# Experts with several blocks placed by a table between the others, and the slot product moved inside the block

## What was changed

The order of the experts is no longer 0 to 31. Experts 0 and 1, whose weights are partly loaded already, stay first. Each other expert gets a key: experts of one block keep their order, and those of several blocks get keys at equal distances between them (31 divided by their number plus one). The place of an expert is the count of smaller keys, and the table now has four rows: the expert of a block, its number within its expert, the expert at a place, and the blocks ahead of a place. SyncE reads the expert of each load from the table. The rows of `slot_rows` are finished before the gates are computed, not behind them. On TensorE the slot product stands behind the first half of the first weights, and no longer ahead of them; the wait for `expert_picked` is gone.

```diff
+ORDER_AT = MAX_BLOCKS + 2 + NEXP
+OFF_GRID = 0.4717
...
+                ("settled", 32), ("place", 32)]
...
+        def expert_at(place):
+            return sp.value_load(table_i[0:1, bass.ds(ORDER_AT + place, 1)], min_val=0, max_val=NEXP - 1)
+
         with sp.Fori(0, NEXP // 4 - 1) as g:
             for u in range(4 * EXPERT_UNITS):
                 if u % EXPERT_UNITS == 0:
                     blocks = blocks_before(4 * g + (u // EXPERT_UNITS + 1))
                 e, j = divmod(u + SLOTS, EXPERT_UNITS)
+                if j == 0 or u == 0:
+                    expert = expert_at(4 * g + e)
                 sp.wait_ge(unit_used, EXPERT_UNITS * blocks + u % EXPERT_UNITS)
-                sp.dma_start(ring[:, u % SLOTS, :], ins["w_moe"][bass.ds(4 * g + e, 1), j, :, :].rearrange("a p n -> p (a n)")).then_inc(unit_in[u % SLOTS], 16)
+                sp.dma_start(ring[:, u % SLOTS, :], ins["w_moe"][bass.ds(expert, 1), j, :, :].rearrange("a p n -> p (a n)")).then_inc(unit_in[u % SLOTS], 16)
         for u in range(4 * EXPERT_UNITS - SLOTS):
             if u % EXPERT_UNITS == 0:
                 blocks = blocks_before(NEXP - 4 + u // EXPERT_UNITS + 1)
             e, j = divmod(u + SLOTS, EXPERT_UNITS)
+            if j == 0 or u == 0:
+                expert = expert_at(NEXP - 4 + e)
             sp.wait_ge(unit_used, EXPERT_UNITS * blocks + u % EXPERT_UNITS)
-            sp.dma_start(ring[:, u % SLOTS, :], ins["w_moe"][NEXP - 4 + e, j, :, :]).then_inc(unit_in[u % SLOTS], 16)
+            sp.dma_start(ring[:, u % SLOTS, :], ins["w_moe"][bass.ds(expert, 1), j, :, :].rearrange("a p n -> p (a n)")).then_inc(unit_in[u % SLOTS], 16)
...
+        done(X.tensor_tensor(several, n_of, const("settled"), ALU.is_gt))
+        done(X.tensor_tensor_scan(out=cum_several, data0=ones[:, 0:NEXP], data1=several, initial=0.0, op0=ALU.mult, op1=ALU.add))
+        done(X.tensor_scalar(spacing, cum_several[:, NEXP - 1:NEXP], 1.0, 1.0 / (NEXP - 1), ALU.add, ALU.mult))
+        done(X.reciprocal(spacing, spacing))
+        done(X.scalar_tensor_tensor(out=shifted, in0=cum_several, scalar=spacing, in1=const("place"), op0=ALU.mult, op1=ALU.subtract))
+        done(X.tensor_tensor(single_key, const("place"), cum_several, ALU.subtract))
+        done(X.tensor_tensor(shifted, shifted, several, ALU.mult))
+        done(X.tensor_tensor(keys[:, 0, :], shifted, single_key, ALU.add))
+
+        two = [P, 2, NEXP]
+        done(X.tensor_tensor(own, keys, ident[:, 0:NEXP].unsqueeze(1).to_broadcast(two), ALU.mult))
+        done(X.tensor_reduce(key_n, own, AX.X, ALU.add))
+        done(X.tensor_scalar(ahead[:, 0, :], keys[:, 0, :], key_n[:, 0:1], None, ALU.is_lt))
+        done(X.tensor_tensor(ahead[:, 1, :], ahead[:, 0, :], n_of, ALU.mult))
+        done(X.tensor_reduce(place_first, ahead, AX.X, ALU.add))
+
+        place, first_block = place_first[:, 0:1], place_first[:, 1:2]
+        done(X.tensor_tensor(next_first, first_block, key_n[:, 1:2], ALU.add))
+        done(X.tensor_scalar(begun, iota, first_block, None, ALU.is_ge))
+        done(X.scalar_tensor_tensor(out=held, in0=iota, scalar=next_first, in1=begun, op0=ALU.is_lt, op1=ALU.mult))
+        done(X.tensor_scalar(table_rows[:, 2, :], iota, place, const("row"), ALU.is_equal, ALU.mult))
+        done(X.tensor_scalar(table_rows[:, 3, :], iota, place, first_block, ALU.is_equal, ALU.mult))
+        done(X.tensor_scalar(table_rows[:, 0, :], held, const("row"), None, ALU.mult))
+        done(X.scalar_tensor_tensor(out=table_rows[:, 1, :], in0=iota, scalar=first_block, in1=held, op0=ALU.subtract, op1=ALU.mult), diag_ready)
         done(X.tensor_tensor_scan(out=cum_of, data0=ones[:, 0:NEXP], data1=n_of, initial=0.0, op0=ALU.mult, op1=ALU.add))
 
-        done(X.tensor_scalar(passed[:, 0, :], cum_of, const("row"), None, ALU.is_le))
-        done(X.tensor_tensor(passed[:, 1, :], passed[:, 0, :], n_of, ALU.mult))
-        done(X.tensor_reduce(of_block, passed, AX.X, ALU.add))
-        done(X.tensor_scalar(of_block[:, 0:1], of_block[:, 0:1], float(NEXP - 1), None, ALU.min))
-        done(X.tensor_scalar(of_block[:, 1:2], of_block[:, 1:2], const("row"), -float(BLOCK), ALU.subtract, ALU.mult))
-
-        done(X.tensor_tensor(table_rows, ident[:, 0:MAX_BLOCKS].unsqueeze(1).to_broadcast([P, 2, MAX_BLOCKS]),
-                             of_block.unsqueeze(2).to_broadcast([P, 2, MAX_BLOCKS]), ALU.mult), diag_ready)
-
         pick_slots()
 
         aux_filled(dve, "table")
-        table = aux_bank("table")[:, 0:2 * MAX_BLOCKS].rearrange("p (a g) -> p a g", a=2)
-        done(X.tensor_copy(slot_base, table[:, 1, :]))
-        X.tensor_copy(table_i[0:1, 0:MAX_BLOCKS], table[0:1, 0, :]).then_inc(used("table"), 1)
+        table = aux_bank("table")[:, 0:4 * MAX_BLOCKS].rearrange("p (a g) -> p a g", a=4)
+        done(X.tensor_scalar(slot_base, table[:, 1, :], float(BLOCK), None, ALU.mult))
+        done(X.tensor_copy(table_i[0:1, 0:MAX_BLOCKS], table[0:1, 0, :]))
+        done(X.tensor_copy(table_i[0:1, ORDER_AT:ORDER_AT + NEXP], table[0:1, 2, 0:NEXP]))
+        X.tensor_copy(table_i[0:1, MAX_BLOCKS + 1:MAX_BLOCKS + 1 + NEXP], table[0:1, 3, 0:NEXP]).then_inc(used("table"), 1)
         aux_taken(dve, "table")
         done(X.tensor_copy(table_i[0:1, MAX_BLOCKS:MAX_BLOCKS + 1], cum_of[0:1, NEXP - 1:NEXP]))
-        done(X.tensor_copy(table_i[0:1, MAX_BLOCKS + 1 + NEXP:], cum_of[0:1, NEXP - 1:NEXP]))
-        done(X.tensor_tensor(table_i[0:1, MAX_BLOCKS + 1:MAX_BLOCKS + 1 + NEXP], cum_of[0:1, :], n_of[0:1, :], ALU.subtract), table_ready)
-
+        done(X.tensor_copy(table_i[0:1, MAX_BLOCKS + 1 + NEXP:ORDER_AT], cum_of[0:1, NEXP - 1:NEXP]), table_ready)
+
+        dve.wait_ge(slots_turned, 1)
+        X.tensor_tensor(slot_rows[32:64], aux_bank("slots")[32:64, 0:TOKENS], slot_rows[32:64], ALU.subtract).then_inc(used("slots"), 1)
+        aux_taken(dve, "slots")
+        dve.sem_inc(pickT_ready, 1)
         dve.wait_ge(top_exp, 1)
         done(X.tensor_reduce(top_sum, top_gate, AX.X, ALU.add))
         done(X.reciprocal(top_sum, top_sum))
         done(X.tensor_tensor(top_gate, top_gate, top_sum.unsqueeze(2).to_broadcast([P, 3, TOPK]), ALU.mult))
         done(X.tensor_tensor(hot_gate4, hot4, top_gate.unsqueeze(3).to_broadcast([P, 3, TOPK, NEXP]), ALU.mult))
         done(X.tensor_reduce(gate_e, hot_gate.rearrange("p t (k e) -> p t e k", k=TOPK), AX.X, ALU.add), gates_placed)
-        dve.wait_ge(slots_turned, 1)
-        X.tensor_tensor(slot_rows[32:64], aux_bank("slots")[32:64, 0:TOKENS], slot_rows[32:64], ALU.subtract).then_inc(used("slots"), 1)
-        aux_taken(dve, "slots")
-        dve.sem_inc(pickT_ready, 1)
         dve.wait_ge(gates_doubled, 1)
         done(X.tensor_copy(sel_now[:, 1, :], gate_e[:, :, 0]))
...
         last.then_inc(aux_ready, 1)
         pe.wait_ge(diag_ready, 1)
         aux_free("table")
-        mm(aux_bank("table")[:, 0:2 * MAX_BLOCKS], ones[0:MAX_BLOCKS, :], table_rows[0:MAX_BLOCKS].rearrange("p a g -> p (a g)"),
+        mm(aux_bank("table")[:, 0:4 * MAX_BLOCKS], ones[0:NEXP, :], table_rows[0:NEXP].rearrange("p a g -> p (a g)"),
            start=True, stop=True).then_inc(aux_ready, 1)
         turn(1)
         for name in ("lg2", "pos", "slots", "table"):
@@ -1997,10 +2034,6 @@
                 u = EXPERT_UNITS * c + j
                 pe.wait_ge(unit_in[u % SLOTS], 48 * g + 16 * (filled(u % SLOTS) + u // SLOTS + 1))
                 return ring[:, u % SLOTS, :].rearrange("p (k c) -> p k c", k=4)
-
-            pe.wait_ge(expert_picked, i)
-            pe.wait_ge(pickT_ready, i)
-            mm(ps[:, 5, 0:TOKENS], pick_e[0:64], slot_rows[0:64], start=True, stop=True).then_inc(pickT_done, 1)
 
             pe.wait_ge(xg_ready, i)
             for half in range(2):
@@ -2018,8 +2051,10 @@
                     last = mm(ps[64 * a:64 * a + 64, half, :], pick_e[0:96, 0:BLOCK], b1_parts[0:96, D * half + HALF * a:D * half + HALF * a + HALF],
                               start=False, stop=True, skip_group_check=True)
                 last.then_inc(unit_used, 1)
-
-            pe.wait_ge(pickT_ready, i)
+                if half == 0:
+                    pe.wait_ge(pickT_ready, i)
+                    mm(ps[:, 5, 0:TOKENS], pick_e[0:64], slot_rows[0:64], start=True, stop=True).then_inc(pickT_done, 1)
+
             scatter(i, 0)
             gather(i + 1)
             pe.wait_ge(act_ready, i)
@@ -2083,6 +2118,9 @@
     c["before"][:] = p[:, None] < p[None, :]
     c["ones"][:] = 1
     c["row"][:, 0] = p
+    c["settled"][:, 0:2] = MAX_BLOCKS
+    c["settled"][:, 2:] = 1
+    c["place"][:] = np.arange(NEXP) - 2 + OFF_GRID
     c["slot_row"][:, 0] = p % BLOCK
     c["stack"][:] = p[:, None] % NEXP == np.arange(NEXP)
     c["k_batch"][:64] = q[:, None] // STEPS % 4 == np.arange(4)[None, :]
```

(21 more changed lines are left out.)

## The computation

```python
D_MODEL, N_EXPERTS, TOP_K, D_FF = 1024, 32, 4, 1024

def moe(x, router_w, router_b, w1, b1, w2, b2):          # x: (320, 1024)
    logits = (x @ router_w).astype(jnp.float32) + router_b
    top_v, top_i = lax.top_k(logits, TOP_K)
    gates = jax.nn.softmax(top_v, axis=-1)
...
    def expert_block(args):
        xblk, e = args
        hdn = xblk @ w1[e] + b1[e]                       # w1[e]: (1024, 2048)
        g, up = hdn[:, :D_FF], hdn[:, D_FF:]
        g = jnp.minimum(g, SWIGLU_LIMIT)
        up = jnp.clip(up, -SWIGLU_LIMIT, SWIGLU_LIMIT)
        act = (up + 1.0) * (g * jax.nn.sigmoid(g * SWIGLU_ALPHA))
        return act @ w2[e] + b2[e]                       # w2[e]: (1024, 1024)
...
    y = jnp.zeros((T + 1, D), yb.dtype).at[tok_buf].add(yb * gate_buf[:, None].astype(yb.dtype))
    return y[:T]
```

## Where the time went without the edit

| quantity | value |
| --- | --- |
| time, median of 3 runs | 1521.84 us (1515.43 to 1524.22) |
| time of the profiled execution | 1517.16 us |
| its span | 1514.7 us |
| TensorE (PE) busy | 1436.5 us, 95% of the span |
| VectorE (DVE) busy | 638.1 us, 42% |
| ScalarE (ACT) busy | 328.7 us, 22% |
| SyncE's queue of loads | 480.18 MB, 76.7% of 16 DMA engines over the span |
| chain that ended last | PE 81%, DMA 13%, DVE 4% |
| PE idle for expert weights (first product of a block) | 18.0 us |
| expert weights, issues | 191 of 2048 KB and 2 of 1024 KB |

### One profiled run, no edit

How to read it: one execution, slowest core, us unless ns; L and a number is a source line. 1 busy time by engine, 2 the same in 40 slices (tenths; PEclk the granted TensorE clock), 3 DMA queues, 4 the chain that set the end, 5 groups by cost and what they waited for, 6 DMA issues and landing times.

```text
span 1514.7 us, 21513 instructions
## 1 busy us (share of the span) xinstructions
PE 1436.5 (95%) x8366; PEld 606.3 (40%) x8367; DVE 638.1 (42%) x1038; ACT 328.7 (22%) x580; POOL 135.6 (9%) x127
## 2 busy tenths in 40 slices
PE   5999999999999959999999999999999999999996
PEld 3455565455654523333333333333333333333332
DVE  1241223654277654435344344334444344443434
ACT  2133332312232331211212111111111111111110
POOL 0000000214149330000000000000000000000000
PEclk9999999999999969999999999999999999999999
DMA  9873533353335969999999999999876999999995
GB/s 375 297 288 112 195 133 123 132 152 120 121 106 155 365 238 428 427 428 429 428 429 428 428 429 428 428 429 429 373 328 275 428 429 427 428 429 428 429 429 210
DMA packets 40957, 495.74 MB, mean 327 GB/s; under 512 B 5492, under 2 KB 6292, under 8 KB 11988
## 3 DMA queue, kind: packets, MB, share of 16 engines
q1 hardware_dynamic: 36052, 480.18, 76.7%
q0 software_dynamic: 4864, 14.98, 3.5%
HBM read 490.41 MB, written 4.73 MB: 327 GB/s over the span
## 4 chain that ended last, share of the span: by engine, by line
PE 81%; DMA 13%; DVE 4%; ACT 1%; issue 1%; SPq 0%; POOL 0%; DVEq 0%; POOLq 0%; ACTq 0%
PE ps L2011 26%; PE ps L1553 17%; PE ps L2036 14%; DMA memory<-in_w_moe 11%; PE ps L1556 5%; PE ps L1933 4%; PE ps L1515 4%; PE ps L1949 3%; PE ps L1531 2%; DMA memory<-in_w_dense 1%; DMA arena<-in_cache_v 1%; PE ps L1954 1%; PE ps L2018 1%; PE ps L1665 1%; PE ps L1692 1%
## 5 line engine op out<-in xcount | busy, mean ns | idle before, releaser
L2011 PE MATMUL ps<-memory,arena 128*64 128x512 f32 x2176 | 484.7, 596 | 18.0 <-DMA memory<-in_w_moe 18.0
L1553 PE MATMUL ps<-memory,xT 128*128 128x512 f32 x672 | 299.0, 599 | 1.8 <-ACT xT L762 1.5
L2011 PEld LDWEIGHTS ps<-memory,arena 128*64 128x64 f32 x2176 | 151.6, 137 | 315.8 <-issue 272.2
L2036 PE MATMUL ps<-memory,arena 128*64 128x512 f32 x1088 | 248.5, 598 | 0.1
L1553 PEld LDWEIGHTS ps<-memory,xT 128*128 128x128 f32 x672 | 125.3, 191 | 151.4 <-issue 148.0
L1465 DVE TENSOR_SCALAR arena<-ps 128x512 f32<-128x512 f32 x34 | 23.5, 691 | 247.2 <-PE ps L2018 247.2
L2036 PEld LDWEIGHTS ps<-memory,arena 128*64 128x64 f32 x1088 | 72.3, 136 | 138.1 <-issue 127.0
L1473 DVE SCALAR_TENSOR_TENSOR xT<-ps,arena,mod 128x1024 f32<-128x1024 f32 x68 | 87.0, 1279 | 8.7 <-PE ps L1949 8.7
L911 ACT ACTIVATE xT<-ps 128x512 f32<-128x512 f32 x35 | 20.9, 597 | 320.4 <-PE ps L1933 317.2
L1476 DVE TENSOR_TENSOR R<-R,xT 128x1024 f32<-128x1024 f32 x68 | 83.3, 1225 | 2.3
L1556 PE MATMUL ps<-memory,xT 128*64 128x256 f32 x672 | 77.7, 384 | 0.0
(11 more groups left out here) (315 smaller groups left out, 1209.7 us busy)
## 6 DMA issues: line engine op xcount, KB each, us to landing
memory<-in_w_moe SPq DMA_DIRECT2D x191, 2048.0 KB, 24.3
memory<-in_w_dense SPq DMA_DIRECT2D x33, 2048.0 KB, 9.4
memory<-in_state POOLq DMA_DIRECT2D x8, 256.0 KB, 7.8
out_sample_retention<-memory POOLq DMA_DIRECT2D x8, 256.0 KB, 5.1
memory<-mod_rows SPq DMA_DIRECT2D x4, 512.0 KB, 9.0
memory<-in_w_moe SPq DMA_DIRECT2D x2, 1024.0 KB, 12.4
arena<-in_b POOLq DMA_DIRECT2D x9, 128.0 KB, 3.5
R<-in_x_prompt SPq DMA_DIRECT2D x1, 1024.0 KB, 10.3
```

Source lines behind the costliest of these rows:

```text
L1553: last = mm(banks[t][0], xT[:, k, t * P:t * P + P], wv[:, k, :], start=(k == 0), stop=(k == KD - 1), skip_group_check=True)
L2011: last = mm(ps[64 * a:64 * a + 64, half, :], xgT[:, k, j % 2, :], wv[:, k, HALF * a:HALF * a + HALF], start=(j % 2 == 0 and k == 0), stop= ...
L2036: last = mm(ps[64 * a:64 * a + 64, 2, :], actT[:, k, j - 4, :], wv[:, k, HALF * a:HALF * a + HALF], start=False, stop=(j == 5 and k == 3), ...
```

## On the chip

The kernel now needs 0.94% less time.

The changed kernel takes 1506.93 us, median of 4 runs (1499.47 to 1507.79), against 1522.54 us for the kernel before beside it. The ratio is 0.9906, with a 95% interval of 0.9878 to 0.9933: it is faster by about 15 us. The profiled execution took 1506.17 us, with a span of 1504.3 us.

What follows compares the result with a forecast made beforehand. TensorE and the weight loads were taken as almost in balance in the experts, with TensorE starving for weights. From 1521.8 us, 16 for the order and 7 for the start were subtracted, giving 1499 us, range 1489 to 1512.

Steps and rivals of the forecast that it cites:

- The order's share: Experts' loop: with double blocks spread to about the 12th and 23rd place, 6 of 22 us of starving stay, gaining 16 us.
- the start's share: Ahead of the first block: slot rows finished before the gates let it start near 549.3 instead of 556.24, gaining 7 us.
- The mechanism: Experts' loop: adjacent double blocks hold the ring, 237 instead of 429 GB/s; spread, each lets loads run ahead before long starving.
- The cause of the old wait: Start: TensorE waits for slot rows that stood behind the gates until 552.61 to 553.09, though the table is ready at 543.1.
- the price of the longer table: VectorE's table chain at the start: about 14 more operations of 0.2 us add 3 us, slot rows then near 546.
- The slot product's place: Inside each block on TensorE: moving the slot product is worth nothing by itself, as TensorE showed no idle there later.
- The strongest case against: Each separated double block stops loads as long as the pair: loads end 18 us later, about 1540 us; slower given 0.04.

## Afterwards

### Why the prediction was right, and which step of it failed

The prediction was 1499 us, faster by 23: 16 us from the new order of the experts and 7 us from an earlier start. The kernel came to 1506.93 us, 15.6 us faster than the kernel before beside it, inside the stated range of 1489 to 1512 us. The order's share was right; the start's share failed, and the time stayed in the range because the order's share was the larger one.

**The main cause is the order of the experts.** With every instruction of the changed kernel kept and only the order set back to 0 to 31, the kernel took 1518.93 us, a ratio to before of 0.9987 (0.9970 to 1.0004), against 0.9906 (0.9878 to 0.9933) with the experts spread. In the traces, the stretch from TensorE's first block of tokens to the end of its last product with expert weights is 944.4 us before, 930.3 us after, and 944.8 us with the order back: 14 us.

**The mechanism is the one foreseen.** The forecast was that two experts of two blocks each, standing close together, stop the weight loads, and that apart from each other they would let the loads run ahead. TensorE needs 27.07 us for a block. The loads need 29.37 us for the weights of an expert: that is the pace of the last four blocks of the starved stretch before, from 945.59 to 1063.07 us. These are the rows of the kernel before (chain; then windows with busy us of PE, PEld, DVE, ACT and POOL, clock, DMA share, GB/s):

```profile
945.59 7.02 PE ps L2011 x32
...
1063.07 7.02 PE ps L2011 x32
...
1025.00:1065.00 40.00, 38.12 (x214) 12.88 (x212) 16.84 (x27) 7.00 (x12) 0.00 (x0) 1.00 0.97 414
1065.00:1105.00 40.00, 40.00 (x217) 13.69 (x215) 13.61 (x25) 6.70 (x9) 0.00 (x0) 1.00 0.94 392
1105.00:1145.00 40.00, 39.99 (x234) 14.11 (x232) 19.74 (x30) 7.29 (x11) 0.00 (x0) 1.00 0.56 237
1145.00:1185.00 40.00, 40.00 (x215) 13.80 (x213) 13.81 (x25) 7.46 (x10) 0.00 (x0) 1.00 0.91 378
```

Before, TensorE waited from about 828 to 1063 us (17.6 us lost in eight blocks). Then the experts of two blocks held the ring (the eight slots of 2 MB into which the weights are loaded), the loads fell to 237 GB/s in one window of 40 us, and TensorE waited again in the last two blocks. After, the loads show two shallow dips of 374 and 390 GB/s, 320 us apart, and the window that had 237 has 429. The spread blocks keep TensorE at work on weights that are there while the loads catch up. TensorE's idle time for expert weights fell from 18.0 to 6.0 us.

**The size of the order's term was nearly right.** The estimate left 6 us of 22 us of starving; in the changed kernel four blocks at 113.14 us and two at 56.53 us against 27.07 each show 4.9 + 2.4 = 7.3 us. The gain was put at 16 us and measures 14.1. The stretch adds up: 34 blocks at 27.07 are 920.4 us, and of the 9.9 us above that, 7.3 are starving and 2.6 the slow first half block (9.64 us against about 7.0). What is left is TensorE's own work: no block behind 1219 us waits for weights.

**The start's term was wrong: 7 us were forecast and 0.6 came.** The forecast was that the slot rows, which TensorE's first small product of a block reads, would be ready earlier if VectorE finished them ahead of the gates, and that a longer table would cost 3 us of that. The cause of the old wait was read rightly: TensorE started 3.15 us after the slot rows, and the slot rows stood behind gates that took 9.5 us (543.13 to 552.58). Moving the slot rows alone, in the kernel before, took the time to 1513.37 us from 1520.6, a ratio of 0.9957 (0.9933 to 0.9981), with the first block 9.4 us earlier. The step that failed is the price of the longer table. It was counted at the operations' own lengths, 14 of 0.2 us, 3 us in all. From the first pick matrix (the 0/1 matrix that gathers the tokens of the first block, a fixed point ahead of the table) to the table's rows it took 13.8 us instead of 4.4, so 9.4 us more. The added operations run past the point where GpSimd begins to subtract token rows, and a one-column addition that takes 0.16 us alone took 6.12 us beside three of these subtractions. With GpSimd kept back until the rows were ready, the chain took 7.8 us, 3.4 more than before, which is what the prediction had counted; the first block started 4.9 us earlier than in the changed kernel and the time was 1500.91 us, a ratio of 0.9863 (0.9836 to 0.9891). That is close to the 1499 forecast; its interval overlaps a little with the changed kernel's, so the size of this gain is less sure than the start that moved.

The trace of the kernel before had the warning. In the middle of its gates stand two operations with times out of proportion to their shape, beside GpSimd's subtractions:

```profile
543.53 1.62 DVE L1426 TENSOR_TENSOR arena<-arena 128x12 f32<-128x12 f32 x1
...
545.19 6.55 DVE L1427 TENSOR_TENSOR arena<-arena 128x384 f32<-128x384 f32 x1
547.12 2.12 POOL L685 TENSOR_TENSOR W<-memory,W 64x1024 bf16<-64x1024 f32 x1
...
551.77 0.81 DVE L1428 TENSOR_REDUCE arena<-arena 128x96 f32<-128x384 f32 x1
```

After the change, where the gates come when GpSimd is idle, the same product of 128x384 takes 0.56 us. It was a held operation, and another operation of two inputs that took its place beside GpSimd could be held as well. The Trainium skill has the rule in "SBUF — State Buffer", section "Who interferes with whom": VectorE and GpSimd share one pair of ports as an exclusive lock, a VectorE instruction with two inputs in SBUF contends with a GpSimd instruction that reads SBUF, and `tensor_reduce` never does. The traces agree: the two-input product took 6.55 us against 0.56 alone, while the reduction at 551.77 us took 0.81 us beside GpSimd, and 0.83 us with GpSimd kept back until the table's rows, where it ran alone.

**A second path moved with the table.** It runs over GpSimd to the loads. TensorE turns the first block's rows only behind the table's product, ScalarE takes them and only then makes the middle parts of the token rows for GpSimd's second round. So the load that SyncE issues behind GpSimd's last part came 25.2 us after the pick matrix instead of 18.1, and the first load of the loop 27.5 us instead of 26.5. The prediction did not follow this path. In the changed kernel and in its three variants the first load of the loop comes 2.35 us after the load that waits for GpSimd, each time; in the kernel before it came 8.4 us after it, behind TensorE's first product. So an earlier start of TensorE alone would not have brought the loads of the changed kernel forward. With GpSimd kept back, TensorE and the first load moved together (4.9 and 4.5 us), and no run separates what each of them gave.

**The slot product's place was rightly put at nothing.** With this product (it spreads the slot rows of a block's expert) back in front of the first weights the kernel took 1504.66 us (1506.93 with the move, with overlapping intervals), and the experts 929.5 us against 930.3.

**The strongest case against did not come.** It was that two separated double blocks would stop the loads as long as the pair did. The two dips cost, in their windows, 40 x (429 - 374) / 429 = 5.1 and 40 x (429 - 390) / 429 = 3.6 us of loads, against 17.9 us in the one window before. The old dip was wider than that window: by the same sum, its four windows above (414, 392, 237 and 378 GB/s) cost 27.5 us.

### What to carry to other kernels

Where compute per item and loads per item are nearly equal, items that use their weights twice are a store of time for the loads: spread them so that each comes when the loads have fallen behind, and no two while the ring is still full. Before pricing small operations that are added to a VectorE chain, look at what GpSimd does at the times they will run, since their own lengths hold only while it is quiet. After a gain at the start of a stretch, follow the other engine's path to the same stretch: with the slot rows moved alone, TensorE started 9.4 us earlier and the first load came 6.6 us earlier, and about 7 us were gained.

### What the runs showed of the hardware

- A VectorE operation held by GpSimd need not get its turn after one GpSimd instruction. The one-column addition of the changed kernel took as long as three in a row (6.12 us). With only the order of the experts put back, three operations waited for one each (2.13, 2.07 and 1.99 us), and with the slot product in front the addition itself and two behind it did (2.09, 2.08 and 2.02 us). The sum stayed at about 6 us.
- A `tensor_scalar` was held as well: with one tensor of 128x64 and one column of scalars as inputs it took 2.13 us beside GpSimd (order put back) and 0.25 us in the changed kernel with GpSimd idle. Whether the tensor or the column made it wait is not shown.
- In the changed kernel TensorE's first half block, behind its idle times of 7.6 and 3.9 us, took 9.64 us, against about 7.0 us later. The granted clock was 0.57 over 545 to 565 us, so mostly the lower of its two levels (1.2 GHz), and 1.00 over 565 to 585 us, the upper one (2.4 GHz).
